# Value, gate and first-branch products ahead of sixteen uninterrupted attention head steps, in an eight-core streaming encoder kernel

## The chip, the cores and the metric

The kernel runs on the eight cores of one Trainium2 chip. Each core has five engines with their own instruction queues: TensorE (PE in the profile, with PEld its weight loads), VectorE (DVE), ScalarE (ACT), GpSimd (POOL) and SyncE (SP, which here only issues DMAs). The metric is the device time in microseconds (us) of the slowest core, for one execution.

## What is computed

One layer of a streaming encoder: a SwiGLU feed-forward half step, a mixer with two parallel branches, and a second feed-forward half step, for 1024 prompt frames and for 8 sample streams of 16 new frames each with a cache of 1024 past rows. The change touches the mixer alone:

```python
xr, gr, q, k, v, fl, ga, gb = jnp.split(h @ p['w_in'], IN_SPLITS, axis=-1)
a_out = jax.nn.gelu(gr) * y_rnn                    # RG-LRU branch
att = attend(q, k, v, logf)                        # 16 heads, head width 64
z = sigmoid(ga) * (a_out @ p['w_br_rnn']) + sigmoid(gb) * (att @ p['w_br_att'])
x = x + (1 + mod[:, 5]) * (z @ p['w_out'])
# attend, per head and per block of 128 queries:
s = q @ k.T * scale + ft_q - ft_k                  # decays; causal mask
out = softmax(s) @ v
```

The prompt's attention is cut by queries: every core has 128 own queries and works with keys and values of up to 1024 positions, so all eight cores run the same program on their own data. Each core also does one sample stream.

## The kernel before

The program is written by hand, one instruction list for each engine, with semaphores between them. Stages follow each other: modulation products, feed-forward 1, projections (xr, gr, k, q), the mixer list `MIX`, the late part (branch and output products), feed-forward 2.

**Weights** come in 106 blocks of 128 x 2048 numbers (1 MB). SP loads a block into one of two raw buffers (`load_w`), ACT rounds it to a high part (`split_w_hi`), DVE or POOL subtracts to get the low part (`split_w_lo`), and TensorE multiplies with three matmuls for each product of parts (`mm3`). There are three pairs of high and low buffers, four late in the mixer. A raw buffer is free again when the low part is made and, for blocks with rows for samples, when the sample products have read it. `LOAD_AT` and `SPLIT_AT` say at which item of `MIX` a block is loaded and split.

**`MIX`** is one list of work items that all five engines walk through, each issuing its own share of an item:

- `("v", i, m)`, value job: 24 matmuls with 256 columns for a quarter i of the value columns and 128 positions m; ACT copies the result out of one of two ring banks (`v_scalar`), DVE makes the low part (`v_vector`) and frees the bank, and SP stores it to the scratch tensor `v_ctx` in memory. `m = 8` is the samples' part. 36 jobs in all.
- `("ga" | "gb" | "brr", n)`, row block: 12 matmuls with 512 columns (`rows_tensor`), and 32 small matmuls for the samples (`rows_samples`). ga and gb are the gates, brr is the first branch. 12 in all.
- `("prep", 0..3)`: constants, queries and the first keys for attention.
- `("step", h)`: one beat of the attention pipeline over 16 heads. On TensorE it is the product with values of head h-2 (`head_values`, 16 matmuls), the turn of the probabilities of head h-1 (`head_turn`, 8 transposes), the scores of head h (`head_scores`, 5 matmuls), and for every second head the turn of a finished pair (`pair_turn`). DVE takes the smallest score (line 1705) and then makes the low part of the turned probabilities, `pT_lo` (line 1708); ACT copies out their high part, `pT_hi` (line 1668), and does the exponential (line 1673). `head_values` waits for `pT_lo`, `head_turn` for the exponential, `head_scores` for the exponential of the head ahead of it.
- `("scores" | "turn" | "values" | "out_s", g)`: attention of the sample stream, with `load_cache_k` and `load_cache_v` bringing 1 MB halves of the caches; `("bra", n)`: row blocks of the second branch.

In the kernel before, steps 0 to 12 stand between value jobs and row blocks, and steps 13 to 18 stand alone. Keys, queries and values of a head are loaded by SP in `step_sync`; `load_values` waits until `head_values` of two heads earlier has ended. SP, like every engine, works off its list in order.

Of the kernel before, what the change touches and what calls it, by code (L numbers as in the profile page):

```python
# [52 lines left out]
def v_jobs(i, first, end):  # L53
# [4 lines left out]
    [("ga", 0), ("ga", 1)] + v_jobs(0, 0, 3) + [("ga", 2)] + v_jobs(0, 3, 6) + [("ga", 3)] + v_jobs(0, 6, 9) +  # L58
    [("prep", 0)] + v_jobs(1, 0, 2) + [("prep", 1)] + v_jobs(1, 2, 3) + [("brr", 0)] + v_jobs(1, 3, 5) + [("prep", 2), ("brr", 1)] +
    v_jobs(1, 5, 6) + [("prep", 3)] + v_jobs(1, 6, 7) +  # L60
    [("step", 0)] + v_jobs(1, 7, 8) + [("brr", 2), ("step", 1)] + v_jobs(1, 8, 9) +
    v_jobs(2, 0, 1) + [("step", 2), ("brr", 3)] + v_jobs(2, 1, 3) + [("step", 3)] + v_jobs(2, 3, 5) + [("step", 4)] +
    v_jobs(2, 5, 7) + [("step", 5)] + v_jobs(2, 7, 9) + [("step", 6)] +
    v_jobs(3, 0, 2) + [("step", 7)] + v_jobs(3, 2, 4) + [("step", 8)] + v_jobs(3, 4, 6) + [("step", 9)] +
    v_jobs(3, 6, 8) + [("step", 10)] + v_jobs(3, 8, 9) +
    [("gb", 0), ("step", 11), ("gb", 1), ("gb", 2), ("step", 12), ("gb", 3)] + [("step", h) for h in range(13, 17)] +
    [("step", 17), ("scores", 0), ("step", 18), ("bra", 0), ("turn", 0), ("bra", 1), ("scores", 1), ("values", 0), ("bra", 2),
# [4 lines left out]
for _item in MIX:  # L72
    if (_item[0] in ("ga", "brr", "gb") or _item[0] == "v") and _item[:2] not in P2_BLOCKS:
        P2_BLOCKS.append(_item[:2])
# [22 lines left out]
def first_at(b):  # L97
    if not B_P2 <= b < B_LATE:
        return MIX_AT[LATE_BLOCKS[b - B_LATE]] if B_LATE <= b < B_LATE + 4 else (-1 if b < B_P2 else len(MIX) + b - B_LATE)
    kind, n = P2_BLOCKS[b - B_P2]  # L100
    return MIX_AT[kind, n, 0] if kind == "v" else MIX_AT[kind, n]


def half_end(b):

    if B_P2 <= b < B_LATE and P2_BLOCKS[b - B_P2][0] == "v":
        return 1000 * B_P2 + MIX_AT["v", P2_BLOCKS[b - B_P2][1], 8]
    return 1000 * B_P2 + first_at(b) if B_P2 <= b < B_LATE + 4 else 1000 * b


def raw_end(b):

    if B_LATE <= b < B_LATE + 4:
        return 1000 * (B_LATE + 3) + 500 + b - B_LATE
# [71 lines left out]
def program(nc, ctx, a, o):  # L186
# [1534 lines left out]
    def load_cache_k(eng, g):  # L1721
        for half in range(2):
            if g:
                eng.wait_ge(sem("s_sc"), g)
# [672 lines left out]
```

## Time and profile before

| | |
|---|---|
| runs | 1641.72, 1644.22, 1777.17 us; median 1644.22 us |
| profiled execution | 1645.8 us, of which the span of its slowest core (core 5) is 1643.9 us |
| spans of the eight cores | 1631.4 to 1643.9 us, mean granted TensorE clock 0.948 to 0.953 |
| busy, core 5 | TensorE 1480.6 us (90%), DVE 948.0 us (58%), ACT 584.0 us (36%), POOL 442.6 us (27%) |

The high run of 1777.17 us is of a disturbed execution and counts only in the sense of the median. Matmuls overlap in the profile, so the start-to-start time of matmuls, not their length, is what one costs. The granted clock is a share of 2.4 GHz: 1.00 is that level and 0.50 is 1.2 GHz. "Idle before" names the event that ended an engine's idle time. All times below are microseconds from the start of core 5's span.

### The profile page before, as it was taken

How to read it: one execution, taken by the hardware profiler on the slowest of the kernel's cores; microseconds unless marked ns; L12 is line 12 of the kernel's file. 1: busy time of each engine (PE TensorE's matmuls, PEld its weight loads, DVE VectorE, ACT ScalarE, POOL GpSimd, SP SyncE). 2: the span in 40 equal slices, each digit the busy share in tenths (PEclk: the TensorE clock that was granted, in tenths of full speed). 3: DMA queues.
4: the chain of work that ended last, by engine and by line, in shares of the span. 5: the costliest groups of instructions: out<-in, count | busy, mean ns of one | idle time of the engine just before them, and what ended most of it. 6: DMA issues, size and time to landing. Idle time of an engine off the chain costs nothing. (4 is left out here: it accounts for less than half of the span.)

```text
span 1643.9 us, 24296 instructions; the slowest of 8 cores (1631.4 to 1643.9 us)
## 1 busy us (share of the span) xinstructions
PE 1480.6 (90%) x10213; PEld 1378.5 (84%) x10213; DVE 948.0 (58%) x1411; ACT 584.0 (36%) x838; POOL 442.6 (27%) x209
## 2 busy tenths in 40 slices
PE   1496999999999999999998999998699995787997
PEld 1396999999999999999987899997688985565775
DVE  5977466565666656632156675785245455246664
ACT  2541312111111111111126657556345545235554
POOL 3443332233322333223334333342121221000000
PEclk9698999999999999999999999999899997598999
DMA  8623324132241322311101122221468778454762
GB/s 253 214 71 109 103 78 169 52 139 103 78 149 65 146 103 78 129 52 52 52 1 51 56 95 88 97 95 63 146 189 222 196 187 248 143 170 156 291 255 95
DMA packets 68046, 206.94 MB, mean 126 GB/s; under 512 B 5984, under 2 KB 31344, under 8 KB 54240
## 3 DMA queue, kind: packets, MB, share of 16 engines
q1 hardware_dynamic: 65536, 200.45, 37.0%
q10 hardware_dynamic: 2400, 4.93, 0.8%
q8 instruction: 81, 1.33, 0.3%
q14 instruction: 29, 0.24, 0.1%
HBM read 190.30 MB, written 15.05 MB: 125 GB/s over the span
## 5 line engine op out<-in xcount | busy, mean ns | idle before, releaser
L456 PE MATMUL psum<-acts,w_hi 128*128 128x348 f32 (+1 forms) x1440 | 467.9, 325 | 23.7 <-DVE acts L705 21.6
L457 PE MATMUL psum<-acts,w_hi 128*128 128x348 f32 (+1 forms) x1440 | 465.6, 323 | 0.0
L458 PE MATMUL psum<-acts,w_lo 128*128 128x348 f32 (+1 forms) x1440 | 462.9, 321 | 0.0
L431 POOL TENSOR_TENSOR w_lo<-w_raw,w_hi 128x2048 fp32r<-128x2048 f32 x52 | 243.1, 4676 | 400.2 <-ACT w_hi L422 400.2
L422 ACT ACTIVATE w_hi<-w_raw 128x2048 fp32r<-128x2048 f32 x106 | 202.3, 1911 | 313.7 <-PE psum L458 189.1
L456 PEld LDWEIGHTS psum<-acts,w_hi 128*128 128x128 f32 x1440 | 272.4, 189 | 28.5 <-issue 22.9
L572 DVE CUSTOM_DVE_ANT_0 ada_junk<-ada_w,c_rep 128x1024 f32<-128x1024 f32 x168 | 275.9, 1642 | 26.9 <-DMA b_ada<-in_b_ada 12.6
L457 PEld LDWEIGHTS psum<-acts,w_hi 128*128 128x128 f32 x1440 | 272.2, 189 | 1.3 <-issue 0.5
L458 PEld LDWEIGHTS psum<-acts,w_lo 128*128 128x128 f32 x1440 | 272.1, 189 | 0.0
L819 DVE SCALAR_TENSOR_TENSOR x<-psum,mods,x 128x328 f32<-128x328 f32 (+1 forms) x352 | 160.5, 484 | 76.5 <-PE psum L458 76.5
L456 PE MATMUL psum<-u_hi,w_hi 128*128 128x348 f32 (+1 forms) x528 | 173.2, 328 | 14.6 <-POOL u_lo L815 7.7
L431 DVE TENSOR_TENSOR w_lo<-w_raw,w_hi 128x2048 fp32r<-128x2048 f32 x54 | 124.0, 2303 | 89.4 <-ACT w_hi L422 89.4
L804 DVE TENSOR_TENSOR gu<-psum,gu 128x348 f32<-128x348 f32 (+1 forms) x66 | 34.1, 517 | 245.1 <-PE psum L458 163.1
L457 PE MATMUL psum<-u_lo,w_hi 128*128 128x348 f32 (+1 forms) x528 | 170.9, 324 | 0.0
L458 PE MATMUL psum<-u_hi,w_lo 128*128 128x348 f32 (+1 forms) x528 | 170.6, 323 | 0.0
L815 POOL TENSOR_TENSOR u_lo<-gu,u_hi 128x348 fp32r<-128x348 f32 (+1 forms) x66 | 81.7, 1237 | 276.7 <-ACT u_hi L797 276.7
L797 ACT ACTIVATE u_hi<-gu 128x348 fp32r<-128x348 f32 (+1 forms) x66 | 32.6, 494 | 280.6 <-DVE gu L804 280.6
L456 PE MATMUL psum<-w_hi,acts 128*128 128x256 f32 (+2 forms) x320 | 99.2, 310 | 26.1 <-POOL w_lo L431 11.5
L456 PEld LDWEIGHTS psum<-u_hi,w_hi 128*128 128x128 f32 x528 | 100.5, 190 | 16.7 <-DVE x L819 8.5
L457 PEld LDWEIGHTS psum<-u_lo,w_hi 128*128 128x128 f32 x528 | 100.7, 191 | 0.1
L458 PEld LDWEIGHTS psum<-u_hi,w_lo 128*128 128x128 f32 x528 | 100.4, 190 | 0.0
L457 PE MATMUL psum<-w_lo,acts 128*128 128x256 f32 (+2 forms) x320 | 96.5, 302 | 0.0
(305 smaller groups left out, 2067.6 us busy)
## 6 DMA issues: line engine op xcount, KB each, us to landing
w_raw<-in_w_blocks SPq DMA_DIRECT2D x106, 1024.0 KB, 7.3
ada_w<-in_w_ada SPq DMA_DIRECT2D x88, 512.0 KB, 4.3
v_ctx<-v_st SPq DMA_DIRECT2D x32, 256.0 KB, 3.4
kf<-k_ctx SPq DMA_DIRECT2D x32, 256.0 KB, 4.8
vs<-v_ctx SPq DMA_DIRECT2D x16, 512.0 KB, 6.0
k_ctx<-st ACTq DMA_DIRECT2D x8, 512.0 KB, 2.7
kc<-in_cache_k SPq DMA_DIRECT2D x4, 1024.0 KB, 11.8
vc<-in_cache_v SPq DMA_DIRECT2D x4, 1024.0 KB, 15.4
```

The costliest lines, as they stand in the source:

```text
L422: eng.activation(w_hi[m][:], w_raw[n][:], ACT.Copy).then_inc(sem("w_hi_done"), 1)
L431: eng.tensor_tensor(w_lo[m][:], w_raw[n][:], w_hi[m][:].bitcast(F32), ALU.subtract).then_inc(sem(f"w_lo_{name}"), 1)
L456: eng.matmul(out, w[0], act[0], start=first, stop=False)
L457: eng.matmul(out, w[0], act[1], start=False, stop=False)
L458: return eng.matmul(out, w[1], act[0], start=False, stop=last)
L572: eng.tensor_tensor_reduce(ada_junk[:], ada_w[n % ADA_RING][:], c_rep[:, s, :], 1.0, 0.0, ALU.mult, ALU.add, mods[:, n // KT, n % KT, s:s ...
L797: eng.activation(ffn_u(t, c)[0], ffn_gu(n, c), ACT.Copy).then_inc(sem("u_hi0"), 1)
L804: eng.tensor_tensor(ffn_gu(n, c), up_bank(n, 1)[:, 0:ffn_width(c)], ffn_gu(n, c), ALU.mult).then_inc(sem("u_done0"), 1)
L815: eng.tensor_tensor(lo, ffn_gu(n, c), hi.bitcast(F32), ALU.subtract).then_inc(sem("u_lo0"), 1)
L819: last = eng.scalar_tensor_tensor(xt[:, d, at], bank[:, local], mods[:, gate, d, s:s + 1], xt[:, d, at], ALU.mult, ALU.add)
```

## The change

The list `MIX` is written anew, and what depends on it follows:

- All 36 value jobs, and all row blocks of ga, brr and gb, come first. Steps 0 to 17 follow with nothing between them.
- The sample products of a row block are an item of their own, `("rs", kind, n)`, two or three jobs ahead of its main product. A raw buffer is so free sooner. Value block 0 is loaded ahead of ga 0, and three blocks instead of two are loaded in the stage before.
- Loads and splits get new places. The cache loads of the samples go one at a time behind steps 8, 9, 10 and 11, instead of all at gb 3. One more weight split goes to POOL.
- The scratch tensor `v_ctx` is laid out by head: a load of one head's values is one run of 4 KB for each partition, and a store of a value job is four runs of 512 bytes where it was one of 2 KB.

```diff
 MIX = (
-    [("ga", 0), ("ga", 1)] + v_jobs(0, 0, 3) + [("ga", 2)] + v_jobs(0, 3, 6) + [("ga", 3)] + v_jobs(0, 6, 9) +
...
-    v_jobs(2, 5, 7) + [("step", 5)] + v_jobs(2, 7, 9) + [("step", 6)] +
-    v_jobs(3, 0, 2) + [("step", 7)] + v_jobs(3, 2, 4) + [("step", 8)] + v_jobs(3, 4, 6) + [("step", 9)] +
...
-    [("gb", 0), ("step", 11), ("gb", 1), ("gb", 2), ("step", 12), ("gb", 3)] + [("step", h) for h in range(13, 17)] +
-    [("step", 17), ("scores", 0), ("step", 18), ("bra", 0), ("turn", 0), ("bra", 1), ("scores", 1), ("values", 0), ("bra", 2),
+    v_jobs(0, 0, 2) + [("rs", "ga", 0)] + v_jobs(0, 2, 3) + [("ga", 0)] + v_jobs(0, 3, 4) + [("rs", "ga", 1)] + v_jobs(0, 4, 6) +
+    [("ga", 1)] + v_jobs(0, 6, 7) + [("rs", "ga", 2)] + v_jobs(0, 7, 9) + [("ga", 2), ("prep", 0)] +
...
+    v_jobs(3, 7, 9) + [("gb", 3)] + [("step", h) for h in range(18)] +
+    [("scores", 0), ("step", 18), ("bra", 0), ("turn", 0), ("bra", 1), ("scores", 1), ("values", 0), ("bra", 2),
...
-    if _b == B_LATE + 3:
+    if _b == B_LATE + 2:
+        LOAD_AT[_b] = max(LOAD_AT[_b], MIX_AT["step", 12])
+    if _b == B_LATE + 3:
         LOAD_AT[_b] = max(LOAD_AT[_b], MIX_AT["step", 16])
-    SPLIT_AT[_b] = max(item_after(HALF_SLOT, _b, half_end), min(LOAD_AT[_b] + 2, first_at(_b) - 2), SPLIT_AT.get(_b - 1, 0))
+    SPLIT_AT[_b] = max(main_at(_half, True) if _half >= B_P2 else 0, min(LOAD_AT[_b] + 3, main_at(_b) - 2), SPLIT_AT.get(_b - 1, 0))
-LO_ENGINE = ["vector" if b >= B_P2 + 3 else "gpsimd" for b in range(N_BLOCKS)]
+LO_ENGINE = ["vector" if b >= B_P2 + 4 else "gpsimd" for b in range(N_BLOCKS)]
...
-    v_dram = scratch("v_ctx", [KT, 128, H, 2 * HD])
+    v_dram = scratch("v_ctx", [H, 128, KT, 2 * HD])
...
-            if B_PROJ + at + 3 < B_P2 + 2:
+            if B_PROJ + at + 3 < B_P2 + 3:
                 load_w(eng, B_PROJ + at + 3)
...
-        eng.dma_start(v_dram[m][:, 4 * i:4 * i + 4, :], v_st[n][:].bitcast(F32).rearrange("p h l d -> p h (l d)")
+        eng.dma_start(v_dram[4 * i:4 * i + 4, :, m, :].rearrange("h p e -> p h e"), v_st[n][:].bitcast(F32).rearrange("p h l d -> p h (l d)")
                       ).then_inc(sem(f"v_stored{n}"), 16)
...
-        eng.dma_start(vs[h % 2][:].bitcast(F32), v_dram[:, :, h, :].rearrange("m p e -> p m e")).then_inc(sem(f"v_loaded{h % 2}"), 16)
+        eng.dma_start(vs[h % 2][:].bitcast(F32), v_dram[h]).then_inc(sem(f"v_loaded{h % 2}"), 16)
...
-            elif item == ("gb", 3):
-                acts_free(eng)
-                eng.dma_start(fs_f, fs_dram).then_inc(sem("fs_loaded"), 16)
-                load_cache_k(eng, 0)
-                load_cache_v(eng, 0)
+                if item[1] == 8:
+                    acts_free(eng)
+                    eng.dma_start(fs_f, fs_dram).then_inc(sem("fs_loaded"), 16)
+                if item[1] in (8, 9):
+                    load_cache_k(eng, 0, item[1] - 8)
+                if item[1] in (10, 11):
+                    load_cache_v(eng, 0, item[1] - 10)
```

TensorE's list at step 6 of the kernel before, where `L1635` is the product with values, `L1621` the turn, `L1611` to `L1613` the scores, `L1643` a pair's turn, and `acts` with 256 columns a value job:

```order
L1635 MATMUL psum<-vs_121,pT_hi 128x128 x8
L1635 MATMUL psum<-vs_121,pT_lo 128x128 x8
L1621 MATMUL psum<-ident,pr 128x128 x8
L1611 MATMUL psum<-k_hi_115,q_both_112 128x512
L1612 MATMUL psum<-k_rest_117,q_pick_114 128x512
L1611 MATMUL psum<-k_hi_115,q_both_112 128x512
L1612 MATMUL psum<-k_rest_117,q_pick_114 128x512
L1613 MATMUL psum<-causal_r,ident_r 128x128
L1643 MATMUL psum<-ident,o_rows 128x128
L456 MATMUL psum<-w_hi,acts 128x256
L457 MATMUL psum<-w_lo,acts 128x256
L458 MATMUL psum<-w_hi,acts 128x256
```

The same place in the changed kernel, whose lines are a few higher (`L1639`, `L1625`, `L1615` to `L1617`, `L1647`); after a step's scores comes at once the next product with values:

```order
L1639 MATMUL psum<-vs_121,pT_hi 128x128 x8
L1639 MATMUL psum<-vs_121,pT_lo 128x128 x8
L1625 MATMUL psum<-ident,pr 128x128 x8
L1615 MATMUL psum<-k_hi_115,q_both_111 128x512
L1616 MATMUL psum<-k_rest_117,q_pick_113 128x512
L1615 MATMUL psum<-k_hi_115,q_both_111 128x512
L1616 MATMUL psum<-k_rest_117,q_pick_113 128x512
L1617 MATMUL psum<-causal_r,ident_r 128x128
L1647 MATMUL psum<-ident,o_rows 128x128
L1639 MATMUL psum<-vs_122,pT_hi 128x128 x8
L1639 MATMUL psum<-vs_122,pT_lo 128x128 x8
```

The 48 or so matmuls between two steps have gone ahead of step 0. SP's list in the kernel before, from gb 3 to step 15; `kc` and `vc` are the caches, `vs` the values of one head:

```order
L408 DMA w_raw<-in_w_blocks 128x2048
L408 DMA w_raw_125<-in_w_blocks 128x2048
L1856 DMA sp<-decay_sample 16x1040
L1725 DMA kc_132<-in_cache_k 128x4x512
L1725 DMA kc_133<-in_cache_k 128x4x512
L1731 DMA vc_134<-in_cache_v 128x4x512
L1731 DMA vc_135<-in_cache_v 128x4x512
L1584 DMA vs_122<-v_ctx 128x8x128
L1584 DMA vs_121<-v_ctx 128x8x128
L1584 DMA vs_122<-v_ctx 128x8x128
```

SP's list in the changed kernel, from step 8 to step 10 (`kf` are a head's keys, `q_raw` its queries):

```order
L1588 DMA vs_121<-v_ctx 128x1024
L1858 DMA sp<-decay_sample 16x1040
L1728 DMA kc_132<-in_cache_k 128x4x512
L1581 DMA kf_119<-k_ctx 64x1024 x2
L1556 DMA q_raw_109<-q_own_prompt 64x2x128 x2
L1588 DMA vs_122<-v_ctx 128x1024
L1728 DMA kc_133<-in_cache_k 128x4x512
L1581 DMA kf_120<-k_ctx 64x1024 x2
L1588 DMA vs_121<-v_ctx 128x1024
L1733 DMA vc_134<-in_cache_v 128x4x512
```

Between two cache halves there is now a head's load of keys and one of values. ACT's list in the kernel before, from the exponential of the samples' scores (`L1794`) to the copy of the last pair (`L1680`):

```order
L1668 ACTIVATE pT_hi<-psum 128x1024
L1680 ACTIVATE att<-psum 128x128
L1794 ACTIVATE sp,stat<-psum,stat 128x1040
L422 ACTIVATE w_hi_129<-w_raw_126 128x2048
L1680 ACTIVATE att<-psum 128x128
```

And in the changed kernel:

```order
L1672 ACTIVATE pT_hi<-psum 128x1024
L1684 ACTIVATE att<-psum 128x128
L1796 ACTIVATE sp,stat<-psum,stat 128x1040
L1684 ACTIVATE att<-psum 128x128
L423 ACTIVATE w_hi_129<-w_raw_126 128x2048
```

The copy of the last pair has changed places with a weight split; DVE's low part of that pair and of that block have changed in the same way.

## Rows read from the trace of the kernel before

**Rows 1.** Busy time by stretches: length, PE, PEld, DVE, ACT, POOL, granted clock, DMA share, GB/s.

```profile
1140.00:1417.40 277.40, 232.44 (x1863) 210.31 (x1863) 128.16 (x179) 119.46 (x169) 55.94 (x31) 0.88 0.68 191
1270.00:1350.00 80.00, 79.77 (x657) 75.19 (x656) 41.76 (x75) 36.96 (x64) 19.08 (x8) 1.00 0.73 185
```

**Rows 2.** Who TensorE waited for, 1140 to 1417.4: total us, times, longest.

```profile
PE psum L456 <- POOL w_lo L431: 11.5, 2, 11.3
PE psum L1635 <- issue: 10.0, 1, 10.0
PE psum L456 <- DVE w_lo L431: 9.6, 3, 4.2
```

**Rows 3.** TensorE in order of time, value jobs and row block ga 3: start, length, idle before.

```profile
1140.13 0.77 PE L456 MATMUL psum<-w_hi,acts 128*128 128x512 f32 x1 [5.21 <-ACT own_tmp L1071]
...
1163.16 0.41 PE L458 MATMUL psum<-w_hi,acts 128*128 128x256 f32 x1
1163.37 0.41 PE L456 MATMUL psum<-w_hi,acts 128*128 128x256 f32 x1
...
1178.03 0.39 PE L456 MATMUL psum<-w_hi,acts 128*128 128x256 f32 x1
...
1186.62 0.40 PE L456 MATMUL psum<-w_hi,acts 128*128 128x512 f32 x1
...
1189.51 1.08 PE L1419 MATMUL psum<-w_raw,h_s 128*32 128x128 f32 x32
1190.53 0.39 PE L456 MATMUL psum<-w_hi,acts 128*128 128x256 f32 x1
```

**Rows 4.** DVE in order of time, the end of the recurrent branch.

```profile
1151.11 0.30 DVE L1249 TENSOR_TENSOR gl<-gl,xc 128x144 f32<-128x144 f32 x1
```

**Rows 5.** TensorE in order of time, steps 13 and 15 to 17.

```profile
1370.97 1.08 PE L1635 MATMUL psum<-vs,pT_hi 128*128 128x128 f32 x8 [0.85 <-DVE s_sum L1432]
...
1374.61 0.22 PE L1613 MATMUL psum<-causal_r,ident_r 128*128 128x128 f32 x1
...
1397.22 1.94 PE L1635 MATMUL psum<-vs,pT_hi 128*128 128x128 f32 x8 [10.03 <-issue]
...
1400.66 1.93 PE L1621 MATMUL psum<-ident,pr 128*128 128x128 f32 x8
...
1406.85 1.16 PE L1635 MATMUL psum<-vs,pT_hi 128*128 128x128 f32 x8 [2.45 <-DVE pT_lo L1708]
...
1409.52 1.93 PE L1621 MATMUL psum<-ident,pr 128*128 128x128 f32 x8
```

**Rows 6.** DVE in order of time, between the scores and the values of step 15.

```profile
1404.44 1.22 DVE L1705 TENSOR_REDUCE stat<-psum 128x1 f32<-128x1024 f32 x1 [2.74 <-PE psum L1613]
1405.59 1.21 DVE L1708 TENSOR_TENSOR pT_lo<-psum,pT_hi 128x1024 fp32r<-128x1024 f32 x1
```

**Rows 7.** Busy time by stretches around that wait, columns as in rows 1.

```profile
1397.20:1404.30 7.10, 7.08 (x29) 6.51 (x29) 0.73 (x3) 1.02 (x1) 0.00 (x0) 0.50 0.30 87
1404.40:1407.70 3.30, 0.85 (x9) 0.85 (x8) 2.35 (x2) 2.00 (x3) 0.00 (x0) 1.00 0.26 82
1407.80:1417.40 9.60, 7.44 (x35) 6.95 (x34) 3.38 (x6) 1.25 (x3) 0.00 (x0) 0.50 0.80 294
```

**Rows 8.** ACT and DVE in order of time, ahead of row block bra 0.

```profile
1426.96 1.90 ACT L422 ACTIVATE w_hi<-w_raw 128x2048 fp32r<-128x2048 f32 x1
1428.76 0.27 ACT L1680 ACTIVATE att<-psum 128x128 fp32r<-128x128 f32 x1
...
1431.10 0.28 DVE L1713 TENSOR_TENSOR att<-psum,att 128x128 fp32r<-128x128 f32 x1
...
```

**Rows 9.** DMA issues: issuing queue, count, KB each, median us to landing.

```profile
w_raw<-in_w_blocks SPq DMA_DIRECT2D x106, 1024.0 KB, 7.3
...
kf<-k_ctx SPq DMA_DIRECT2D x32, 256.0 KB, 4.8
vs<-v_ctx SPq DMA_DIRECT2D x16, 512.0 KB, 6.0
```

More of the change, by code:

```diff
@@ L72 @@
 for _item in MIX:
-    if (_item[0] in ("ga", "brr", "gb") or _item[0] == "v") and _item[:2] not in P2_BLOCKS:
+    if _item[0] == "rs":
+        P2_BLOCKS.append(_item[1:])
+    elif _item[0] == "v" and _item[2] == 0:
         P2_BLOCKS.append(_item[:2])
@@ L94, with main_at @@
 RING_JOBS = {item: n for n, item in enumerate(x for x in MIX if x[0] == "v" or x[0] == "step" and x[1] >= 4 and x[1] % 2 == 0)}
[L97 to L114, printed above, removed]
-    return 1000 * B_P2 + first_at(b) if B_P2 <= b < B_LATE else 1000 * b
+def main_at(b, last=False):
+    kind, n = P2_BLOCKS[b - B_P2] if b < B_LATE else LATE_BLOCKS[b - B_LATE]
+    if kind == "v":
+        return MIX_AT[kind, n, 8 if last else 0]
+    return MIX_AT.get((kind, n), len(MIX) + n)
 def ring_slots(sizes, end_of):
@@ L122, in ring_slots @@
     for b in range(N_BLOCKS):
-        size = max(sizes[at] for at in sizes if at <= b) if b >= min(sizes) else 0
+        size = max(sizes[at] for at in sizes if at <= b)
         n = min(range(size), key=lambda m: ends[m])
@@ L127, in ring_slots, with half_end, raw_end @@
     return slots
+def half_end(b):
+    return 1000 * B_P2 + main_at(b, True) if B_P2 <= b < B_LATE + 4 else 1000 * b
+def raw_end(b):
+    return 1000 * (B_LATE + 3) + 500 + b - B_LATE if B_LATE <= b < B_LATE + 4 else 1000 * b
 RAW_RING, HALF_RING, RAW_DEEP, HALF_DEEP = 2, 3, 6, 4
@@ L1719, in program, with load_cache_k, load_cache_v @@
     S_NEW, S_PV, S_TURN = 2560, 2560 + 128, 2560 + 256
[L1721 to L1724, printed above, removed]
-            eng.dma_start(kc[half][:], a["cache_k"][:, 4 * g:4 * g + 4, 512 * half:512 * half + 512]).then_inc(sem(f"kc_loaded{half}"), 16)
-    def load_cache_v(eng, g):
-        for half in range(2):
-            if g:
-                eng.wait_ge(sem("s_pv"), g)
-            eng.dma_start(vc[half][:], a["cache_v"][:, 4 * half:4 * half + 4, 512 * g:512 * g + 512]).then_inc(sem(f"vc_loaded{half}"), 16)
+    def load_cache_k(eng, g, half):
+        if g:
+            eng.wait_ge(sem("s_sc"), g)
+        eng.dma_start(kc[half][:], a["cache_k"][:, 4 * g:4 * g + 4, 512 * half:512 * half + 512]).then_inc(sem(f"kc_loaded{half}"), 16)
+    def load_cache_v(eng, g, half):
+        if g:
+            eng.wait_ge(sem("s_pv"), g)
+        eng.dma_start(vc[half][:], a["cache_v"][:, 4 * half:4 * half + 4, 512 * g:512 * g + 512]).then_inc(sem(f"vc_loaded{half}"), 16)
     def sample_scores(eng, g):
@@ L1845, in mix_sync @@
             for b in LOAD_AT:
-                if LOAD_AT[b] == at:
+                if LOAD_AT[b] == at and b > B_P2 + 2:
                     load_w(eng, b)
@@ L1871, in mix_tensor @@
                 rows_tensor(eng, *item)
-                rows_samples(eng, *item, values)
-                pairs += item[1] % 2
+            elif kind == "rs":
+                rows_samples(eng, *item[1:], values)
+                pairs += item[2] % 2
             elif kind == "bra":
@@ L1916, in mix_gpsimd @@
     def mix_gpsimd(eng):
-        split_w_lo(eng, B_P2 + 2)
+        split_w_lo(eng, B_P2 + 3)
         for item in MIX:
```

39 lines of the change are left out of this document (24 added, 15 removed).

## The prediction

> **What bounds the kernel now.** I read the busy time by stretches first. The mixer's dense part and the steps, from the first gate product to the sample scores, take 277.4 us, and TensorE is busy for 232.4 of them [rows 1]. Where value jobs and steps alternate, from 1270 to 1350, it is busy for 79.8 of 80 us at full clock: there the two kinds of work hide each other's waits. The list of waits, read next, says where the rest goes: 11.3 us for one low weight part of POOL near the start, 9.6 us in three waits for such parts of DVE, and 10.0 us once for nothing that the profile names [rows 2]. That last wait stands ahead of a product with values of step 15 [rows 5], at a time when SP has put four cache halves of 1 MB ahead of three loads of values; I take it for a load that landed late. TensorE in order of time gives the prices of the pieces, and DVE in order of time shows what a bare step waits for.
>
> **Prices.** Three value jobs of 24 matmuls run from 1178.03 to 1186.62, so 2.86 us each; ga 3 takes from 1186.62 to 1189.51, 2.89 us; its sample products 1.02 us [rows 3]. At the lower clock a matmul of 256 columns costs 0.21 us, so a value job 5.1 us [rows 3].
>
> **The dense part, all of it ahead of step 0.** TensorE begins as before at 1140.1, since the first value job waits for the last projection's result as ga 0 did [rows 3].
> - Jobs v 0,0 (at the lower clock, 5.1) and v 0,1 (2.9) and the samples of ga 0 (1.0) end at 1149.1.
> - Now a new wait. The third value job needs the ring bank of the first, which DVE frees, and DVE's list has the recurrent branch first; its last product stands at 1151.11 and takes 0.30 [rows 4]. With the low part behind it, TensorE goes on at 1151.9: 2.8 us lost. Queued behind it on TensorE are ga 0 and all else, so the loss is whole. The old wait of 11.3 us for v 0's low part goes: that block's raw buffer and halves are ready before the projections end.
> - What is left is 34 value jobs (97.2), 12 row products (34.7) and 11 sample groups (11.2): 143.1 us.
> - Loads: 15 blocks in about 155 us are one in 10 us. A load takes 7.3 us to land [rows 9], and there are two raw buffers, so I cost them at nothing but for three places where two blocks are loaded and split together. There DVE's split (2.3 us) stands ahead of freeing a bank; I take 0.5 us for each of two that show. Stores of 512-byte runs and the loads of values as long runs carry the same bytes, and the ring has two jobs' time for a store. Zero is what I take; the bound on the other side is rival 3.
>
> The dense part so ends at 1151.9 + 143.1 + 1.0 = 1296.0.
>
> **The bare steps.** A bare step can be read from step 15. Its scores end just ahead of 1404.44. DVE finds the smallest, then makes the low part of the turned probabilities, done at 1406.80, and TensorE starts the next product with values at 1406.85 [rows 5, 6]. So between scores and values lie 2.45 us in which TensorE has nothing, every step. Before, a value job or two filled them. What TensorE does in a step depends on its clock. At full clock step 13 takes from 1370.97 to 1374.83, 3.86 us, and a cycle would be 3.86 + 2.45 = 6.3 us. At the lower one step 15 takes from 1397.22 to its successor at 1406.85, 9.63 us with its wait [rows 5].
>
> Which clock holds is the main choice. The granted clock stood at 0.50 (1.2 GHz) through step 15, rose to 1.00 (2.4 GHz) just after TensorE had been busy with a turn and scores, and while it was up TensorE was idle for those 2.45 us; from 1407.8 it was back at 0.50 and stayed there through 7.4 us of work in the next 9.6 [rows 7]. So the very wait that each bare step has brings the clock down, and I take the lower clock. A short rise may come again after scores: in step 16 it cut the product with values from 3.44 us (1397.22 to 1400.66) to 2.67 (1406.85 to 1409.52), 0.77 us [rows 5]. If one step in two or three has that, a cycle is 9.3 us. The bounds are 6.3 and 9.63.
>
> TensorE: Matmul & The Clock Gate, in the Trainium skill, section "Loop structure matters more than you think", sets dense matmul work with other engines' work beside it against bursts with waits between them, which run at the lower clock; by that rule this change takes the good form apart. The trace agrees, as the rows above.
>
> Steps 0 and 1 have no values product. At falling clock: scores 1.1, the wait 2.45, turn and scores 2.9, the wait 2.45: 8.9 us. Steps 2 to 15 are 14 cycles of 9.3, 130.2 us. Step 16 then starts at 1296.0 + 8.9 + 130.2 = 1435.1, where it started at 1406.85 before [rows 5]: **28.2 us later**. The dense part gains what it no longer waits, and the bare steps lose more: 14 times 9.3 us where TensorE's work at full clock is 3.9.
>
> DMAs of a step: SP issues 0.5 MB of keys (in two loads), a query and 0.5 MB of values. Values are issued when the product two heads earlier ends and are wanted two cycles later, about 15 us at 9.3 us a cycle; they took 6.0 us [rows 9]. With the cache halves, 2 MB a step over steps 8 to 11 are some 225 GB/s, less than the 294 seen in the last stretch [rows 7]. No cost; the 10.0 us of step 15 go with it, and are already out of my sum.
>
> **The end.** Step 16 on is the same list on TensorE, at the same clock, so it costs as before, but for one exchange. The last pair's copy on ACT stood behind a weight split (1426.96 to 1428.76) and its low part on DVE behind another, at 1431.10 [rows 8]. Now the copy starts at 1426.96 and takes 0.27, DVE's part starts at about 1427.3: bra 0 starts 3.8 us sooner. The split's own user, bra 3, comes much later.
>
> **Sum.** 28.2 - 3.8 = 24.4 us more than the profiled execution's 1645.8 us: **1670.2 us**. The median of the runs is 1.6 us below that execution, so against it this is 1.6% more. About 2% (33 us) is what a measurement of this kernel can tell from no change.
>
> **The rivals.**
> 1. *The clock stays up.* 2.45 us of idle between bursts of 3.86 may be little enough if TensorE enters them warm from a dense part. Then 14 cycles of 6.3 give 42 us less, and the first steps 1: 1670 - 43 = 1627 us, a gain of 1%. For it speaks that step 13 began at full clock behind 0.85 us of idle; against it, the fall behind 2.45 us [rows 7]. Chance 0.12. The same page, in its table "Why this matters for your kernels", makes only longer idle stretches than this the danger; by that rule this rival would be the case, and the trace does not bear it out.
> 2. *Values come late.* Place: steps 9 to 13, where a load of values stands in SP's queue behind a cache half. It decides once DMA moves under 225 GB/s there, or keys (4.8 us a load, [rows 9]) hold SP up so that values are issued late. Price: one such wait as measured, 10.0 us [rows 2]: 1680 us, slower. All eight cores load caches at once, and would now do it while TensorE has no other work to hide it. Chance 0.15.
> 3. *The dense part isn't dense.* Two raw buffers must bring a block in every 10 us, and a store of a value job has four times as many runs. If each of the three double loads waits for its low part as long as the longest DVE wait of before, 4.2 us [rows 2], that is 12.6 us: 1683 us. Against it: from 1270 to 1350 nothing was waited for [rows 1], though with fewer loads in it. Chance 0.10.
>
> **How the numbers follow.** The forecast has 0.60, its own spread being 1660 (a cycle of 8.6) to 1678 (9.63 and a few us of waits), and some 0.08 of it lie over 1677, which is 2% above the median. The rest, 0.03, I leave for a gain over 2%, for which no mechanism here has the price. Faster by over 2%: 0.03. Within 2%: 0.52 + 0.12 = 0.64. Slower by over 2%: 0.08 + 0.15 + 0.10 = 0.33. The range of 1650 to 1686 holds the forecast, most of rivals 2 and 3, and leaves out rival 1 and combinations.
>
> **What would show it.** In the changed kernel's profile: TensorE busy without a break from 1152 to 1296, with one wait of about 3 us ahead of it; then a granted clock near 0.55 over 130 us, product with values starting 9.3 us apart, each behind an idle 2.45 us ended by DVE's line for pT_lo; no wait there ended by a DMA; bra 0 some 4 us sooner behind the sample scores. A granted clock near 1 in the steps, or cycles under 8 us, would make the prediction wrong on the fast side; idle times that a low weight part or nothing named ends, on the slow one.

## The result, and the profile after

The changed kernel takes 1674.35 us, the median of 5 runs (1672.31 to 1715.01). The kernel before took 1646.5 us on the same chip. The ratio is 1.0176, with a 95% interval of 1.0137 to 1.0214: **slower by 1.8%**, where 1670 us and 1.6% were forecast. The interval excludes no change; whether the loss is over 2% it leaves open. (Two of the five runs of each kernel are of disturbed executions, which ratios leave out; the medians of the other three are 1674.03 and 1644.22 us.) The profile of after is of core 7, whose span is 1670.4 us; that of before had 1643.9. The spans differ by 26.5 us, and the sum of the prediction had 24.4.

Busy time by stretches, core 7 of the changed kernel, columns as in [rows 1]: the two value jobs and the new wait, the rest of the dense part, steps 0 and 1, steps 2 to 15.

```profile
1140.00:1152.00 12.00, 9.26 (x83) 8.86 (x83) 11.14 (x12) 1.81 (x3) 6.59 (x3) 0.78 0.16 46
1152.00:1301.50 149.50, 145.80 (x1311) 133.04 (x1310) 50.98 (x61) 53.13 (x75) 20.46 (x15) 0.98 0.62 184
1301.50:1315.30 13.80, 4.96 (x20) 3.88 (x18) 5.78 (x4) 8.24 (x11) 2.36 (x1) 0.73 0.21 60
1315.30:1442.20 126.90, 93.62 (x413) 85.42 (x413) 50.94 (x94) 48.18 (x75) 30.58 (x13) 0.63 0.56 160
```

The dense part is dense: 145.8 of 149.5 us busy at a granted clock of 0.98. The steps are not, and their clock is 0.63. Who TensorE waited for there, which answers to [rows 2]:

```profile
PE psum L1639 <- DVE pT_lo L1712: 37.9, 16, 2.4
PE psum L457 <- DVE v_st L1315: 6.4, 3, 3.4
PE psum L1625 <- ACT pr L1677: 6.4, 1, 6.4
PE psum L457 <- ACT own_tmp L1072: 5.2, 1, 5.2
```

The 11.3 us for POOL's low part and the 10.0 us that nothing named ended are gone. In their place stand sixteen waits of up to 2.45 us for the low part of the turned probabilities (L1712), one in each step, and a wait of 6.4 us ahead of step 1's turn. TensorE in order of time, after its waits at the start, in the dense part, in two of the steps, and at row block bra 0 (which answer to [rows 3] and [rows 5]):

```profile
1151.07 0.58 PE L457 MATMUL psum<-w_hi,acts 128*128 128x256 f32 x1 [2.74 <-DVE v_st L1315]
...
1231.71 0.39 PE L457 MATMUL psum<-w_hi,acts 128*128 128x256 f32 x1 [3.42 <-DVE v_st L1315]
...
1301.49 0.39 PE L1615 MATMUL psum<-k_hi,q_both 128*128 128x512 f32 x1
...
1309.03 1.33 PE L1625 MATMUL psum<-ident,pr 128*128 128x128 f32 x5 [6.39 <-ACT pr L1677]
...
1351.41 1.35 PE L1639 MATMUL psum<-vs,pT_hi 128*128 128x128 f32 x8 [2.45 <-DVE pT_lo L1712]
...
1360.45 1.11 PE L1639 MATMUL psum<-vs,pT_hi 128*128 128x128 f32 x8 [2.23 <-DVE pT_lo L1712]
...
1368.40 1.28 PE L1639 MATMUL psum<-vs,pT_hi 128*128 128x128 f32 x8 [2.45 <-DVE pT_lo L1712]
...
1462.73 0.77 PE L457 MATMUL psum<-w_hi,att 128*128 128x512 f32 x1 [2.79 <-DVE att L1717]
```

The first product with values starts at 1315.26 and that of step 16 at 1442.14, so the 14 cycles take 126.88 us, 9.06 each. DVE in one of those waits shows the chain that [rows 6] showed in step 15 of before: smallest, then low part.

```profile
1358.04 1.22 DVE L1709 TENSOR_REDUCE stat<-psum 128x1 f32<-128x1024 f32 x1 [2.74 <-PE psum L1617]
1359.18 1.21 DVE L1712 TENSOR_TENSOR pT_lo<-psum,pT_hi 128x1024 fp32r<-128x1024 f32 x1
```

Two places took longer than forecast. ACT in order of time shows the one in the dense part, and ahead of step 1:

```profile
1227.09 1.91 ACT L423 ACTIVATE w_hi<-w_raw 128x2048 fp32r<-128x2048 f32 x1 [3.91 <-DMA w_raw<-in_w_blocks]
1228.90 0.36 ACT L1304 ACTIVATE v_st<-psum 128x256 fp32r<-128x256 f32 x1
1230.86 0.38 ACT L1304 ACTIVATE v_st<-psum 128x256 fp32r<-128x256 f32 x1 [1.59 <-DMA v_ctx<-v_st]
...
1302.38 1.90 ACT L423 ACTIVATE w_hi<-w_raw 128x2048 fp32r<-128x2048 f32 x1
...
1307.77 1.11 ACT L1677 ACTIVATE pr<-psum,stat 128x1024 f32<-128x1024 f32 x1 [2.19 <-DVE stat L1709]
```

And DVE beside it:

```profile
1229.03 2.29 DVE L432 TENSOR_TENSOR w_lo<-w_raw,w_hi 128x2048 fp32r<-128x2048 f32 x1 [2.73 <-ACT w_hi L423]
1231.24 0.74 DVE L1315 TENSOR_TENSOR v_st<-psum,v_st 128x256 fp32r<-128x256 f32 x2
...
1304.32 2.29 DVE L432 TENSOR_TENSOR w_lo<-w_raw,w_hi 128x2048 fp32r<-128x2048 f32 x1 [7.10 <-ACT w_hi L423]
1306.52 1.22 DVE L1709 TENSOR_REDUCE stat<-psum 128x1 f32<-128x1024 f32 x1
```

At 1227 ACT stands in its list at the split of brr 3, whose load was issued together with brr 2's and came second; two finished value jobs wait behind it in the ring, and TensorE stands still until 1231.71. (ACT's own wait of 1.59 us for a store ends while DVE is still at the low part, so it does not set that time.) At 1302 the split of bra 1, placed behind gb 3, stands on ACT and DVE just as head 0's scores end (1302.6): its low part keeps the smallest of head 0 waiting to 1306.52. ACT and DVE ahead of bra 0 answer to [rows 8]; the last pair's copy now stands ahead of the weight split:

```profile
1462.00 0.27 ACT L1684 ACTIVATE att<-psum 128x128 fp32r<-128x128 f32 x1
1462.15 1.91 ACT L423 ACTIVATE w_hi<-w_raw 128x2048 fp32r<-128x2048 f32 x1
```

The two waits of some 3 us in the dense part are each followed by a stretch at the lower clock, directly behind the first and 0.9 us behind the second (columns as in [rows 1]):

```profile
1151.07:1154.50 3.43, 3.43 (x17) 3.43 (x18) 0.27 (x1) 0.00 (x0) 0.00 (x0) 0.55 0.77 191
1232.60:1236.00 3.40, 3.40 (x18) 3.40 (x18) 0.00 (x0) 0.00 (x0) 0.00 (x0) 0.51 1.03 276
```

### The profile page after: what moved, and what is told of

Same layout as the page of the kernel before. It is cut to its first block and busy times, and to the rows that moved or that the text cites. A ratio compares the mean times of both kernels' runs of the same rounds, so it can differ in the third digit from the quotient of the medians.

```text
span 1670.4 us, 24297 instructions; the slowest of 8 cores (1661.8 to 1670.4 us)
## 1 busy us (share of the span) xinstructions
PE 1507.0 (90%) x10213; PEld 1405.2 (84%) x10213; DVE 947.5 (57%) x1410; ACT 580.6 (35%) x834; POOL 447.6 (27%) x210
## 3 DMA queue, kind: packets, MB, share of 16 engines
q10 hardware_dynamic: 2400, 4.93, 0.8%
## 5 line engine op out<-in xcount | busy, mean ns | idle before, releaser
L432 POOL TENSOR_TENSOR w_lo<-w_raw,w_hi 128x2048 fp32r<-128x2048 f32 x53 | 247.9, 4677 | 399.6 <-ACT w_hi L423 399.6
L573 DVE CUSTOM_DVE_ANT_0 ada_junk<-ada_w,c_rep 128x1024 f32<-128x1024 f32 x168 | 277.8, 1654 | 27.0 <-DMA b_ada<-in_b_ada 12.3
L457 PE MATMUL psum<-w_hi,acts 128*128 128x256 f32 (+2 forms) x320 | 97.4, 304 | 11.7 <-DVE v_st L1315 6.4
```

The source lines that it names most:

```text
L432: eng.tensor_tensor(w_lo[m][:], w_raw[n][:], w_hi[m][:].bitcast(F32), ALU.subtract).then_inc(sem(f"w_lo_{name}"), 1)
L457: eng.matmul(out, w[0], act[0], start=first, stop=False)
L573: eng.tensor_tensor_reduce(ada_junk[:], ada_w[n % ADA_RING][:], c_rep[:, s, :], 1.0, 0.0, ALU.mult, ALU.add, mods[:, n // KT, n % KT, s:s ...
```

## The experiments

Three theories were to be told apart. **A**: the bare steps cost the 2.45 us of DVE's chain each, and with them the clock. **B**: loads (values behind cache halves) set the cycle. **C**: the dense part lost more than its one wait. The changed kernel's own trace speaks for A; the runs below ask what each is worth. Ratios are to the kernel before in the same runs, whose median was 1645.0 us for the first four, 1646.1 for the next and 1646.2 for the last four. "First values to step 16" is always the 14 cycles that took 126.9 us above.

**1. The wait shortened.** In the DVE part of a step:

```diff
-        if h < H:
-            eng.wait_ge(sem("pa_s"), h + 1)
-            eng.tensor_reduce(stat[:, 8 + h:9 + h], psum[:, 0:1024], AX.X, ALU.min).then_inc(sem("pa_mn"), 1)
         if 1 <= h < H + 1:
             eng.wait_ge(sem("pa_ph"), h)
...
+        if h < H:
+            eng.wait_ge(sem("pa_s"), h + 1)
+            eng.tensor_reduce(stat[:, 8 + h:9 + h], psum[:, 0:1024], AX.X, ALU.min).then_inc(sem("pa_mn"), 1)
```

> The changed kernel with two DVE instructions exchanged in every step: the low part of the turned probabilities (pT_lo) now stands ahead of the smallest score. Theory (each bare step waits 2.45 us for DVE's smallest score and pT_lo in a row, and that wait also brings the clock down): pT_lo is then made while TensorE still works on the scores, the product with values follows the scores almost at once, and the idle 2.45 us go. At the lower clock a cycle is TensorE's own 7.2 us instead of the 9.06 us measured, 14 x 1.86 = 26 us less, near 1648 us; should the clock come up as well, the chain of turn, pT_hi, pT_lo, smallest score and exponential gives some 5.6 us a cycle, 48 us less, near 1626 us. Rival (the exponential's chain binds the step, and pT_lo is only the last name in it): the wait moves to the turn, the cycle stays at 9 us, 1670 to 1675 us.

Measured: 1655.1 us, ratio 1.0061 (1.0045 to 1.0077), some 19 us less than the changed kernel. The rival is excluded, and the gain is less than the 26 us that were expected at the lower clock. The first seven cycles of the profiled core (4) are 6.7 us and the waits ahead of values 0.5 to 0.9. The rest, from step 9, take up to 10.0, and there B appears. TensorE's waits, 1310 to 1425:

```profile
PE psum L1639 <- DVE pT_lo L1709: 13.6, 12, 4.7
PE psum L1639 <- issue: 9.7, 3, 4.5
PE psum L1639 <- DMA vs<-v_ctx: 2.6, 1, 2.6
```

The same core by stretches, cycles 1 to 7 and from there to the last:

```profile
1312.80:1359.60 46.80, 39.36 (x206) 34.23 (x206) 25.69 (x47) 24.38 (x36) 16.57 (x7) 0.74 0.63 169
1359.60:1425.00 65.40, 45.04 (x232) 41.20 (x232) 31.62 (x56) 28.71 (x43) 14.13 (x6) 0.71 0.82 234
```

So 19 us of the loss hang on the order of two DVE instructions, and the clock is only partly back.

**2. The clock held up.** TensorE gets eight matmuls more behind each step's scores; nobody reads their results.

```diff
             head_scores(eng, h)
...
+            for _ in range(8):
+                eng.matmul(ps[ROWS_BANK][:, 0:512], ident_r[:], w_hi[HALF_SLOT[B_LATE][0]][:, 0:512], start=True, stop=True)
```

> The changed kernel with eight matmuls of 512 columns behind the scores of each of the sixteen steps; they write a free bank, their result is never read, and the outputs are unchanged. At full clock they take 8 x 0.233 = 1.9 us of the 2.45 us wait, at the lower clock 8 x 0.427 = 3.4 us. Theory (it is the clock that makes a bare step cost 9.06 us): the clock stays at 1.00, a cycle is 3.86 + 2.45 = 6.3 us, 14 x 2.76 = 39 us less than the changed kernel, near 1635 us, with more work on TensorE. Rival (the clock does not follow from the wait, or costs little): granted clock near 0.6 in the steps, and 3.4 us of added work in a 2.45 us wait makes each cycle about 1 us longer, near 1688 us.

Measured: 1651.96 us, ratio 1.0045 (1.0028 to 1.0061). Work was added to the engine that bounds the kernel, and the kernel got 22 us faster than the changed one. The first six cycles of the profiled core (6) take 6.34 us at full clock, as theory A has it. It missed the size (1635 was expected): two later products with values wait for something that is no DVE instruction, 1.83 us in step 9 and 4.43 us in step 14, and the clock falls behind each. The first row of this pair is the six cycles, the second the rest:

```profile
1318.80:1356.80 38.00, 34.95 (x226) 29.78 (x225) 22.11 (x41) 21.18 (x34) 14.25 (x6) 1.00 0.64 168
1356.80:1426.00 69.20, 56.05 (x326) 48.55 (x326) 34.28 (x60) 31.07 (x46) 16.58 (x7) 0.90 0.77 240
```

**3. The caches at once.** All four halves are loaded at step 8, as the kernel before did at gb 3.

```diff
-                if item[1] in (8, 9):
-                    load_cache_k(eng, 0, item[1] - 8)
-                if item[1] in (10, 11):
-                    load_cache_v(eng, 0, item[1] - 10)
+                if item[1] == 8:
+                    for half in range(2):
+                        load_cache_k(eng, 0, half)
+                    for half in range(2):
+                        load_cache_v(eng, 0, half)
```

> The changed kernel with all four 1 MB cache halves issued at step 8, where it has one each at steps 8 to 11. Theory (a load of values is issued two cycles, about 13 to 15 us, before it is wanted, and the 10.0 us wait of the kernel before came from four halves and two weight blocks at once): 4 MB at 290 GB/s are 14 us ahead of the values of head 9, so one step waits 0 to 5 us for values, 1674 to 1679 us. Rival (the spread over four steps is what keeps the steps free of DMA waits): a wait of about 10 us as before, near 1684 us. Second rival (no effect at all): no wait ended by anything but DVE, 1674 us.

Measured: 1683.02 us, ratio 1.0240 (1.0204 to 1.0277). This interval still overlaps a little with the changed kernel's. In the trace the effect is plain: in step 11 TensorE has one wait, of 3.0 to 9.7 us on the eight cores, that the 9 us cycles do not hide, and the rival was right. Its row on the profiled core (4):

```profile
1401.53 1.72 PE L1639 MATMUL psum<-vs,pT_hi 128*128 128x128 f32 x7 [9.56 <-issue]
```

This speaks for the four halves in one place as the cause of the 10.0 us of [rows 2], which run 11 asks of the kernel before itself, and for their spreading as the good part of the change.

**4. The layout of values.** `v_ctx` is put back to one block per 128 positions, as before.

```diff
-    v_dram = scratch("v_ctx", [H, 128, KT, 2 * HD])
+    v_dram = scratch("v_ctx", [KT, 128, H, 2 * HD])
```

> The changed kernel with the layout of v_ctx put back: 2 KB runs in the stores of value jobs, 512-byte runs in the loads of a head's values. Theory (the layout's cost and gain both lie beside other work): loads of values land in about 6.0 instead of 5.0 us, nobody waits for them, time unchanged within 2 us of 1674. Rival (the layout is worth something, on either side): the one wait on a stored value job's buffer in the dense part (3.4 us) goes, 1671 us; or loads of values are waited for near the cache halves, 1680 us or more.

Measured: 1680.97 us, ratio 1.0212 (1.0189 to 1.0234), against 1.0176 (1.0137 to 1.0214) with the new layout. Stores take 3.9 us to land instead of 3.2 and loads of values 5.7 instead of 5.0 (medians of the profile page). That is more than the 1674 expected, and where the rival has it, but not for its reason: no product with values waits longer than 2.45 us. The two intervals overlap. In the profiled executions the mean of the eight spans grows by 4.4 us, of which 1.4 lie in the dense part and 1.8 are a later start. So the new layout does not hurt; that it helps is not shown.

**5. Bra 1's split behind step 1.** This is the place at 1302.

```diff
+    if _b == B_LATE + 1:
+        SPLIT_AT[_b] = max(SPLIT_AT[_b], MIX_AT["step", 1])
```

> The changed kernel with one placement altered: the split of branch block bra 1 (high part on ACT, low part on DVE) stands behind step 1 instead of behind gb 3. In the changed kernel ACT rounded that block at 1302.38 (1.90 us) and DVE made its low part at 1304.32 (2.29 us), just when step 0's scores had ended (1302.6), so the smallest of head 0 came at 1306.52 only and TensorE waited 6.39 us ahead of step 1's turn. My theory: the 3.9 us are lost to that split and nothing else is waiting there. Expected: the wait ahead of step 1's turn about 2.5 us, steps 0 and 1 together 9.9 us instead of 13.8, and the kernel 3.9 us sooner: 1670.5 us, ratio to the kernel before 1.0155 +- 0.001. Rival: the first step waits for other things as well (its keys and the rounding of the query), or the split costs the same two steps later: 1674, ratio 1.0176.

Measured: 1671.59 us, ratio 1.0148 (1.0132 to 1.0163), 0.28% less than the changed kernel's ratio where 0.21% was expected; the two intervals overlap, so the evidence is the stage. On the profiled core (3) steps 0 and 1 take from 1301.61 to 1309.84, 8.2 us where it was 13.8, on all eight 8.2 to 9.6 us, and the wait is the one forecast for a bare step:

```profile
1305.31 1.09 PE L1627 MATMUL psum<-ident,pr 128*128 128x128 f32 x8 [2.56 <-ACT pr L1679]
```

**6. The exchange in the kernel before.** The edit is that of run 1.

> The kernel before, with one exchange on DVE: the low part of the turned probabilities of the last head stands ahead of the smallest of the next. In its steps 13 to 17 nothing covers the chain between scores and values; the exchange shortened TensorE's wait in a bare step of the changed kernel from 2.45 to about 0.8 us and the cycle from 9.06 to 6.7. Theory of the clock and the wait: steps 13 to 17 gain at least the 1.2 us of the shorter wait each where nothing else is late, and up to 2.4 where the clock stays up; the 10.0 us wait ahead of step 15 stays, since it is a load's: 1638 us, between 1635 and 1642, ratio 0.996. Rival: in steps that stand between value jobs the smallest is then late by the wait for the turned probabilities, and its softmax with it; those steps have a cover of 5 us or more, so I expect nothing, but if the cover is short it costs some 1 us a step: 1650, ratio over 1.003.

Measured: 1651.06 us, ratio 1.0016 (1.0005 to 1.0028), which both miss: no gain, and less loss than the rival had. The rival's mechanism is there, though: of the steps between value jobs two cycles go from 9.8 to 11.0 us and one to 12.0 (the profiled core, 6), so their cover was short. The bare steps gain (the cycle behind step 15 is 7.75 us where it was 9.63), and the late load takes part of that; its wait is longer by 0.7 us than in [rows 5]:

```profile
1403.12 1.94 PE L1635 MATMUL psum<-vs,pT_hi 128*128 128x128 f32 x8 [10.76 <-issue]
```

**7. Clock held up, no caches beside the steps.** Run 2 with 5's edit, and the cache halves at steps 13 to 16.

```diff
-                if item[1] in (8, 9):
-                    load_cache_k(eng, 0, item[1] - 8)
-                if item[1] in (10, 11):
-                    load_cache_v(eng, 0, item[1] - 10)
+                if item[1] in (13, 14):
+                    load_cache_k(eng, 0, item[1] - 13)
+                if item[1] in (15, 16):
+                    load_cache_v(eng, 0, item[1] - 15)
```

> The changed kernel with eight matmuls of 512 columns, whose results nobody reads, behind each step's scores (as in the earlier run with such fillers), the split of bra 1 behind step 1, and the cache halves loaded at steps 13 to 16 instead of 8 to 11. With the fillers alone six cycles took 6.34 us at full clock, and the eight from step 8 on 12.1 us more than that together, three of them behind waits of 1.8 to 4.4 us ahead of a product with values. Theory: those waits are loads of values that share the DMA engines and SP's queue with the cache halves. Expected: cycles of 6.34 us up to step 12 at a granted clock of 1.00, and late values, if any, in steps 14 to 17 only; some 8 us of the 12.1 gone and 3.9 for the split: 1640 us, range 1636 to 1644. Rival: the loads of a step alone (keys, query, values) are too slow for a cycle of 6.3 us, and the lateness builds up over the steps: the waits come at steps 8 to 12 all the same, 1648 us.

Measured: 1641.54 us, ratio 0.9972 (0.9962 to 0.9982), as expected. Steps 4 to 15 take 76.4 us on the profiled core (4), twelve cycles of 6.37 at full clock, and there nothing waits for a load (on two other cores one product each waits 2.2 and 2.9 us for what may be one):

```profile
1329.40:1405.80 76.40, 70.20 (x450) 59.93 (x451) 43.80 (x81) 41.28 (x66) 26.16 (x11) 1.00 0.73 203
```

This takes 33 us off the changed kernel, more than its loss of 28: the loss is in the wait of 2.45 us, the clock that goes with it, and one misplaced split. By runs 2 and 5 these are worth 22 and some 4 us; the rest, some 7 us, is my estimate for the cache halves, whose place counts once the cycle is short.

**8. The exchange, no caches beside the steps, no extra matmuls.** The edits of runs 1 and 5, and the cache halves of 7.

> The changed kernel with three edits: the low part of the turned probabilities ahead of the smallest on DVE, the split of bra 1 behind step 1, and the cache halves at steps 13 to 16 instead of 8 to 11; no fillers. With the exchange alone the cycles were 6.7 us up to step 8 and the rest 11.9 us more than that together. Theory: those 11.9 us come of values that land late beside the cache halves, and of the clock that falls in those waits. Expected: cycles of 6.7 us to step 12, and of the rest some 8 us gained, with 3.9 for the split: 1643 us, range 1639 to 1648; so about as fast as the kernel before, by a different road. Rival: the lateness builds up without the cache halves too: 1651 us.

Measured: 1645.37 us, ratio 0.9987 (0.9977 to 0.9998), in the range. The rival is partly right too: the profiled core (6) still has two waits for values, in steps 12 and 14, with no cache half in front of them in SP's queue (a weight block stands ahead of the second, at 1381.2).

```profile
PE psum L1641 <- DMA vs<-v_ctx: 6.6, 2, 3.5
```

**9. Brr 3's split four places later.** This is the place at 1227.

```diff
+    if _b == block_of("brr", 3):
+        SPLIT_AT[_b] = max(SPLIT_AT[_b], MIX_AT["v", 2, 2])
```

> The changed kernel with one placement altered: the split of recurrent branch block brr 3 stands behind value job v 2,2 instead of behind brr 1. In the changed kernel brr 2 and brr 3 are loaded together; ACT waited 3.91 us for the second of them (its high part at 1227.09) ahead of copying two finished value jobs out of the psum ring, and TensorE then waited 3.42 us at 1231.71 for a ring bank and had 1.7 us more work from a clock of 0.50 behind it. My theory: this is what the double load costs, where the prediction had 0.5 us. Expected: the wait at 1231.71 under 0.5 us, no fall of the clock there, step 0 about 5 us sooner (about 157 us behind the first value product instead of 162.1), and 1669.5 us, ratio to the kernel before 1.0146. Rival: the ring waits for the store of an earlier value job (a DMA wait of 1.59 us stands behind ACT's), and the time only moves: 1673 us or more.

Measured: 1674.35 us, ratio 1.0179 (1.0166 to 1.0193): no gain. The mechanism is right and the gain isn't there. On core 7 the wait is gone, and from the first value product to the first scores it takes 156.5 us (1134.30 to 1290.83) instead of 162.1; the mean of the eight cores falls from 161.5 to 158.6. But the slowest core, 2, has a wait at another place of the dense part, and needs 162.2:

```profile
1195.21 0.39 PE L459 MATMUL psum<-w_hi,acts 128*128 128x256 f32 x1 [2.75 <-DVE v_st L1317]
```

Its first value product starts at 1140.25; the cores of this run start between 1131.3 and 1140.2. The mean of the eight spans, 1665.7 against 1666.0, does not move either: of the 2.9 us won in the dense part the later start takes 1.6 (in the mean, against the profiled run of the changed kernel), the part behind the sample scores 0.7 and the cycles 0.2. None of these three is touched by the edit; they are what differs between one execution and the next.

**10. All of it.** The edits of runs 1, 5, 7 and 9, with six extra matmuls a step:

```diff
-            for _ in range(8):
+            for _ in range(6):
```

> The changed kernel with all that the earlier runs point to: low part of the turned probabilities ahead of the smallest, six matmuls of 512 columns behind each step's scores whose results nobody reads, the splits of bra 1 and brr 3 later, the cache halves at steps 13 to 16. With eight such matmuls and the old order on DVE a cycle was 6.34 us, TensorE waiting 0.54 for the low part. With the exchange the loop runs through low part, smallest, softmax, rounding of a key and rounding of the turned probabilities, 1.23 + 1.22 + 1.30 + 1.05 + 1.01 = 5.8 us. Theory: at full clock a cycle is 5.9 us, 14 of them 6 us less than in that run, and brr 3's place gives up to 5 more: 1631 us, range 1627 to 1638, ratio 0.991, faster than both kernels. Rival: 1 MB of keys and values a cycle of 5.9 us is some 180 GB/s at 8 cores, and the loads fall behind in steps 9 to 16 as they did with the exchange and no fillers (waits of 3.1 and 3.5 us there): 1640 us.

Measured: 1643.45 us, ratio 0.9976 (0.9960 to 0.9992). My figure missed and the rival held. Single cycles of 5.2 to 5.8 us do occur, but then loads fall behind: on the profiled core (4) the 14 cycles sum to 103.9 us, and on the others to 92.5 to 96.4. The wait on core 4, and how long four loads of values took to land, 1360 to 1392 there (shortest, median, longest):

```profile
1389.22 1.09 PE L1643 MATMUL psum<-vs,pT_hi 128*128 128x128 f32 x4 [8.03 <-issue]
```

```profile
DMA to landing us min/median/max: 3.8/8.4/12.3
```

**11. The kernel before, caches spread.** Only that part of the change: one half at each of steps 13 to 16.

```diff
             elif kind == "step":
                 step_sync(eng, item[1])
+                if item[1] in (13, 14):
+                    load_cache_k(eng, 0, [item[1] - 13])
+                if item[1] in (15, 16):
+                    load_cache_v(eng, 0, [item[1] - 15])
             elif item == ("gb", 3):
...
-                load_cache_k(eng, 0)
-                load_cache_v(eng, 0)
```

> The kernel before with its four cache halves loaded at steps 13 to 16, one each behind the step's own loads, instead of all four behind gb 3. This is one part of the change alone. Theory: the wait of 10.0 us ahead of step 15's product with values is a load of values queued behind 4 MB of caches; in the changed kernel's order the same four at once cost one wait of 9.56 us. Expected: no wait over 4 us in steps 13 to 16, the kernel 6 to 9 us faster: 1638 us, ratio 0.995. Rival: what is late is the DMA work as a whole (2 weight blocks beside the caches), and it comes out as two or three shorter waits of the same sum, or in the sample part, which then waits for its caches: 1645 us, ratio 1.000.

Measured: 1640.4 us, ratio 0.9965 (0.9952 to 0.9978). That is 5.8 us, just short of the 6 to 9 expected, and the interval excludes the rival's 1.000. That no wait in steps 13 to 16 would be over 4 us missed: the one of 4.93 us in step 14, for DVE's low part, stands here as it does in the kernel before. The product with values of step 15 now waits 2.23 us where it waited 10.03 [rows 5]:

```profile
1391.48 1.97 PE L1635 MATMUL psum<-vs,pT_hi 128*128 128x128 f32 x8 [2.23 <-DVE pT_lo L1708]
```

**12. The kernel before, caches spread, exchange in the bare steps.** The edit of 11, and of run 1 for the last heads only: ahead of the low part, and behind it,

```diff
-        if h < H:
+        if h < min(H, 13):
...
+        if 13 <= h < H:
```

> The kernel before with the cache halves at steps 13 to 16 and, from step 13 on only, the low part of the turned probabilities ahead of the smallest. In all steps that exchange made the kernel before slower by 0.2%: its steps between value jobs went from 9.8 to 11.0 us, its bare ones were shorter, and the wait for the late load took most of that. Theory: without the late load the bare steps 13 to 16 gain 1 to 2 us each: 1632 us, range 1629 to 1638, ratio 0.992. Rival: with shorter steps the spread loads are late too: 1638 us as without the exchange.

Measured: 1637.37 us, ratio 0.9952 (0.9939 to 0.9966). The 1632 us expected missed, at the edge of its range; the rival, 1638, has the figure. It is still the fastest version, faster than both kernels. Over 11 it is 3 us by the medians, and those two intervals overlap. It does not come of late loads, as the rival had it: the bare steps gained, two cycles of 7.7 us where 11 has 8.8 and 9.7, and the third pays. Its product waits 3.49 us, for DVE's low part, and the cycle ahead of it is 10.7, where 11 has 9.6.

## Why the prediction was right, and which of its steps missed

- **TensorE's start and the new wait.** Right. Forecast: resume at 1151.9, 11.8 us behind the first value product, with 2.8 us lost. Measured: 1151.07, 11.7 us behind 1139.38, with 2.74 lost to DVE's copy of the ring.
- **The rest of the dense part: missed by 6.3 us.** The term read "three places where two blocks are loaded and split together ... I take 0.5 us for each of two that show". It took 150.4 us instead of 144.1. One such place alone cost 3.42 us (1231.71), because the second block of the pair, issued between 1214.2 and 1215.1, is there only at 1227.1, 12 us later, and ACT's list waits for it in front of the ring, with DVE's low part behind it; the 7.3 us of [rows 9] is the median of all 106 loads. SP issued four loads of keys, 1 MB together, right behind the pair, and how much of the 12 us is theirs no run tells. In run 9 core 7 has no such wait. What else is missing is the clock: the sum had everything behind 1151.9 at the full one, and some 3 us of work behind each of the two long waits ran at the lower. A matmul of a value job costs 0.21 us there instead of 0.12, so that is an estimated 1.3 and 1.5 us. With 3.42 and a wait of 0.28, and less the 1.0 allowed, it makes 5.5 of the 6.3; the rest stays open. Rival 3 had this mechanism, at twice its size.
- **Steps 0 and 1: missed by 4.9 us.** "8.9 us" left out what else is in DVE's list at gb 3. Measured 13.77: the split of bra 1 on ACT and DVE kept the smallest of head 0 waiting. Run 5, which moves that split, brings them to 8.2.
- **The cycle.** Right, a little high: 9.06 us for 9.3, so 126.9 for 130.2. The idle time of 2.45 us ended by the low part's line came out in all steps as forecast, and the granted clock is 0.63 where "near 0.55" was said. A rise came more often than in one step of two or three, and it can give more than the 0.77 us allowed: the cycle from 1360.45 to 1368.40 takes 7.95 us, 1.7 less than 9.63.
- **"No cost" for the cache halves.** Right only because the cycle is long. At 9.06 us no wait in the steps is ended by a load. At 6.3 to 6.7 us (runs 1 and 2) waits of 1.8 to 4.5 us appear from step 9 on, which is rival 2 at less than its price; run 8 shows that not all of them hang on the cache halves. Together (run 3) the halves make a wait of 9.56 us at 9 us cycles too, 7.1 more than the usual one.
- **The end.** The exchange is right to the tenth: from the sample scores to bra 0 it takes 10.27 us (1452.46 to 1462.73) where it took 14.10, so 3.8 less. From bra 0 to the end the two profiled cores differ by 4.7 us more, 207.7 against 212.4. That is no effect of the change: the other seven cores of before took 207.5 to 209.1, and core 5 waited 2.6 us for a half of the value cache where no other core of before waited over 0.2. So this term, which brings the sum nearer to the forecast, is luck of the profiled core.
- **The sum.** TensorE's start gives 0.75 us less than forecast, the dense part 6.3 more, steps 0 and 1 4.9 more, the cycles 3.3 less, step 16 to the sample scores 0.3 less, and the profiled core's end 4.7 less: 24.4 + 2.1 = 26.5. The forecast was near by luck in part: its mechanism for the steps holds, but its errors had both signs, and two steps of it were mis-sized by 11 us together.
- **Rival 1, the clock stays up.** It did not: no idle time of the cycles is over 2.45 us, and the clock is 0.63. The Trainium skill (TensorE: Matmul & The Clock Gate, table "Why this matters for your kernels") warns only of idle stretches longer than these and so would have full clock here; the trace does not agree, with 0.63, and the measurement decides. The same page of the Trainium skill, in its section "Loop structure matters more than you think", warns that matmuls with a long wait between them run at the lower clock; the trace agrees, with waits of 2.45 us and a clock of 0.63. Run 2 adds the other direction: work put into the gaps brings 1.00 and a shorter time.

## What to carry to other kernels

Count what two interleaved kinds of work hide for each other before they are taken apart: here DVE's 2.45 us per step, covered by value jobs, became a wait on the critical path, and through the clock it also slowed the 3.9 us of TensorE's work beside it. Where an edit puts steps bare, look first at the order of the two or three instructions in the gap, and at each split or load that the new order happens to place at the seam; the two were worth 19 us of the kernel's time and 5.5 us of the stage here. Take a change apart and keep its parts separately: of this one, spreading the cache loads alone made the kernel before 0.35% faster.

## What the runs showed of the hardware that was not expected

- With waits of only 0.5 to 0.9 us ahead of the values and up to 0.4 us ahead of the turn, and 39.4 of 46.8 us busy, the granted clock is still 0.74 (run 1). With 35.0 of 38.0 busy it is 1.00 (run 2).
- Extra matmuls made the kernel faster: eight a step, 1.9 us of TensorE's time from start to start, took, with the full clock that came with them, a cycle from 9.06 to 6.34 us.
- A load of values can take far longer to land than its median: up to 12.3 us in run 10, and up to 10.2 us in the changed kernel, where the median is 5.0 and the 9 us cycles hide it. In the wait of run 10 DMA moves 205 GB/s on that core, where the second stretch of run 2 has 240, so the core's own rate alone does not explain it; what does is open:

```profile
1375.20:1389.20 14.00, 5.62 (x36) 4.73 (x37) 5.44 (x10) 6.22 (x10) 4.95 (x3) 0.85 0.83 205
```

- The cores of one run start the mixer up to 10 us apart (1130.1 to 1139.9 in the profiled run of the changed kernel), and the metric is that of the slowest. A gain of 2.9 us in the mean of the cores' dense part was none in the kernel's time (run 9).
